# V transposes ahead of the P*V products, and the attention result behind the operand work, in an interleaved attention loop

**Trace summary.** How to read it: one execution, slowest core, us unless ns; L and a number is a source line. 1 busy time by engine, 2 the same in 40 slices (tenths; PEclk the granted TensorE clock), 3 DMA queues, 4 the chain that set the end, 5 groups by cost and what they waited for, 6 DMA issues and landing times. The chain is left out here.

```text
span 4300.9 us, 48720 instructions
## 1 busy us (share of the span) xinstructions
PE 3941.1 (92%) x19562; PEld 3224.4 (75%) x19562; DVE 1837.2 (43%) x3076; ACT 1383.9 (32%) x2082; POOL 1422.2 (33%) x644
## 2 busy tenths in 40 slices
PE   6999998999989999899997888899999879999998
PEld 4777766777777776777765777789999668876886
DVE  4544445644554444374354556331111555543113
ACT  3223334332332333432233444231111334443222
POOL 1225543655422453355550110122222100023442
PEclk9999999999999999999998998899999889999999
DMA  2123332444321233234431000112221100012332
GB/s 86 56 61 103 110 91 66 127 127 129 103 61 57 88 116 92 75 118 132 127 109 34 25 25 20 40 44 59 64 64 56 51 15 15 14 50 69 94 97 74
DMA packets 544397, 316.69 MB, mean 74 GB/s; under 512 B 35828, under 2 KB 517167, under 8 KB 544175
## 3 DMA queue, kind: packets, MB, share of 16 engines
q1 hardware_dynamic: 543903, 312.53, 24.6%
q10 hardware_dynamic: 272, 1.05, 0.1%
HBM read 311.44 MB, written 2.10 MB: 73 GB/s over the span
## 5 line engine op out<-in xcount | busy, mean ns | idle before, releaser
L443 POOL TENSOR_TENSOR wlo<-wraw,whi 128x1024 fp32r<-128x1024 f32 (+5 forms) x640 | 1422.0, 2228 | 2843.6 <-ACT whi L436 2842.3
L459 PE MATMUL acc<-hh,whi 128*128 128x512 f32 (+2 forms) x2744 | 1071.7, 391 | 71.0 <-POOL wlo L443 32.8
L461 PE MATMUL acc<-hh,wlo 128*128 128x512 f32 (+2 forms) x2744 | 1040.0, 379 | 0.0
L460 PE MATMUL acc<-hl,whi 128*128 128x512 f32 (+2 forms) x2744 | 1038.2, 378 | 0.0
L436 ACT ACTIVATE whi<-wraw 128x1024 fp32r<-128x1024 f32 (+5 forms) x640 | 625.9, 980 | 866.2 <-DMA wraw<-in_ffn_w 263.4
L459 PEld LDWEIGHTS acc<-hh,whi 128*128 128x128 f32 x2744 | 522.4, 190 | 212.7 <-POOL wlo L443 54.8
L460 PEld LDWEIGHTS acc<-hl,whi 128*128 128x128 f32 x2744 | 523.0, 191 | 91.0 <-issue 11.8
L461 PEld LDWEIGHTS acc<-hh,wlo 128*128 128x128 f32 x2744 | 522.1, 190 | 85.8
L1358 DVE TENSOR_TENSOR t<-acc,sq 128x768 f32<-128x768 f32 (+1 forms) x44 | 36.3, 825 | 501.6 <-PE acc L461 501.6
L459 PE MATMUL ob<-hh,whi 128*128 128x512 f32 (+2 forms) x576 | 219.9, 382 | 20.6 <-DVEq L764 20.1
L660 DVE TENSOR_SCALAR y<-acc 128x512 f32<-128x512 f32 (+1 forms) x80 | 59.6, 745 | 356.4 <-PE acc L461 356.4
(11 more groups left out here) (367 smaller groups left out, 6043.4 us busy)
## 6 DMA issues: line engine op xcount, KB each, us to landing
wraw<-in_ffn_w SPq DMA_DIRECT2D x120, 512.0 KB, 3.7
wraw<-in_w_in SPq DMA_DIRECT2D x102, 512.0 KB, 3.7
wraw<-in_ada_w SPq DMA_DIRECT2D x96, 512.0 KB, 3.9
wraw<-in_w_up SPq DMA_DIRECT2D x88, 512.0 KB, 3.9
wraw<-in_w_down SPq DMA_DIRECT2D x32, 512.0 KB, 4.3
wraw<-in_w_out SPq DMA_DIRECT2D x16, 512.0 KB, 4.1
wraw<-in_w_mkv SPq DMA_DIRECT2D x16, 512.0 KB, 4.0
wraw<-in_ab_w_in SPq DMA_DIRECT2D x14, 512.0 KB, 3.7
```

The lines of the kernel that those rows point to most:

```text
L443: e.tensor_tensor(wlo[0:rows, s, a:b, 0:w], wraw[0:rows, s, a:b, 0:w], whi[0:rows, s, a:b, 0:w].bitcast(F32), ALU.subtract).then_inc(lo_re ...
L459: e.matmul(o, wh, xh, start=first, stop=False)
L460: e.matmul(o, wh, xl, start=False, stop=False)
L461: return e.matmul(o, wl, xh, start=False, stop=last)
```

**Timings so far.**

- median of 3 runs: 4302.7 us
- the profiled execution: 4302.7 us, span 4300.9 us
- TensorE matmul busy: 3941.1 us (92%)
- VectorE, ScalarE, GpSimd busy: 1837.2, 1383.9, 1422.2 us
- TensorE waits for the ScalarE copy ahead of P*V, in all: 48.8 us, 47 times
- TensorE waits for the release of `ob[1]` (L764), in all: 25.1 us, 51 times
- stage 2335 to 2695 us (grouped and differential), TensorE busy: 309.0 us
- stage 3515 to 3825 us (16 heads), TensorE busy: 289.7 us
- stage 640 to 710 us (part of a memory attention), TensorE busy: 61.4 us
- granted TensorE clock, whole kernel: 0.955

**Computes.**

```python
def mla_attend(q_nope, q_rope, kv_parts):
    logits = [(jnp.einsum('bqhd,bkhd->bhqk', q_nope, kn)
               + jnp.einsum('bqhr,bkr->bhqk', q_rope, kr)).astype(F32) * scale
              for kn, kr, _ in kv_parts]
    probs = joint_softmax(*logits)
    outs = [jnp.einsum('bhqk,bkhd->bqhd', p.astype(v.dtype), v) for p, (_, _, v) in zip(probs, kv_parts)]
    return functools.reduce(jnp.add, outs)
```

**Change tried.** In the program of TensorE the transposes of a V tile are issued ahead of the P*V products of item n-1 instead of behind them. In that of VectorE `result(n - 1)` is issued behind the lo halves or V copy of the job that ended in the last tick and behind `combine(n + 1)`, instead of ahead of both. Nothing else is changed; the instructions are the same ones.

```diff
@@ -853,6 +853,8 @@
                 if n + 1 < N:
                     ready(its[n + 1]["need"])
                     scores(n + 1)
+                if vt and not (wide and tick):
+                    values(vt)
                 if 1 <= n <= N:
                     t = its[n - 1]
                     ready(t.get("need_v", t["need"]))
@@ -863,8 +865,6 @@
                         mm = e.matmul(ob[0][:, 0:t["dv"]], sq[:, 0, j * P:j * P + P], vj, start=j == 0,
                                       stop=j == len(t["v"]) - 1)
                     mm.then_inc(s_pv, 1)
-                if vt and not (wide and tick):
-                    values(vt)
                 if 0 <= n < N:
                     t = its[n]
                     if len(t["maps"]) == 2:
@@ -1093,8 +1093,6 @@
                 if n + 1 < N:
                     for m in range(len(its[n + 1]["maps"])):
                         maxima(n + 1, m)
-                if 1 <= n <= N:
-                    result(n - 1)
                 if ends(before):
                     j, s = jobs[before[0]], slots[before[0]]
                     if j["kind"] in ("rope", "pool", "conv2") or j["kind"] == "plain" and j.get("rx"):
@@ -1120,6 +1118,8 @@
                 if n + 1 < N and len(its[n + 1]["maps"]) == 2:
                     combine(n + 1)
                     combs += 1
+                if 1 <= n <= N:
+                    result(n - 1)
                 if ends(tick):
                     j = jobs[tick[0]]
                     s = slots[tick[0]] = c.turn("slab") if wide else None
```

**Predicted.** TensorE, the busiest engine in the interleaved attention loops, was taken as the bound, with the change acting only through its gaps. 6 - 4 - 3 + 6 = +5 us on 4302.7, about 4307 us, 8 in 10 between 4292 and 4324.

**Outcome.** Change in run time: +1.1%.

The changed kernel takes 4354.9 us (median of 6 runs, 4350.52 to 4362.95), the kernel before 4306.0 us beside it (6 runs, 4297.61 to 4315.08). The ratio is 1.0114, with a 95% interval from 1.0096 to 1.0133: slower by 1.1%, where +5 us was forecast.

The account below looks back on a forecast made before the run.

Parts of the forecast that it names:

- The 16-head stage: V transposes of kv tiles put ahead of P*V make TensorE idle about 1.75 us; +0.4 us for 14 heads, +6 us.
- The grouped stage's V tiles: Grouped and differential stage: VectorE's V copy could start about 0.6 us earlier, shortening the projection wait; eight tiles, -4 us.
- The memory stages: Two memory stages: six V tiles whose VectorE copy could start earlier, holding the next projection back less; -3 us.
- Result behind combine: Differential steps: the moved result must fit in VectorE's 0.75 us wait; about 0.3 us lost per step, 24 steps, +6 us.
- The step that failed: Remaining stages of the interleaved loops: the long projections hide everything, so no cost or gain was added.
- A premise: Interleaved attention loops: TensorE is busiest, and the change pays or costs only through its small gaps waiting on ScalarE or VectorE.
- The forecast's other side: ScalarE's kv copies come sooner in most heads: all projection-buffer waits (25 us) vanish, 4285 us; faster by over 0.3%: 0.15.

**Why the prediction was wrong.**

**The outcome.** The change made the kernel 49 us slower (ratio 1.0114, interval 1.0096 to 1.0133); 4307 us, +5 us, was forecast. The main cause is the result's late place on VectorE, together with the lower TensorE clock that came with the idle gaps. The late result keeps `ob[0]` occupied, so that TensorE's P\*V products wait for its release: 31.7 us + 12.2 us of such waits, of which there were none before, while their waits for the ScalarE copy fell from 48.8 to 18.0 us. With VectorE's part alone the kernel took 4342.5 us (ratio 1.0094, 1.0065 to 1.0122). It lengthens the grouped and differential stage by 21.4 us, as the full change does there (21.3 us), and the dilated stages by about 5 us each (six profiled stages with the result moved behind the operand block averaged 186.3 us, ten with it in place there 180.9 us). TensorE's idle time is 16.0 to 16.4 us in each of those six and 13.7 to 14.2 us in each of the ten; the rest of the 5 us is busy time of the same matmuls. The second cause is the wait of the V transposes for the second ScalarE copy of a kv tile, in the 16-head stage, 12.7 us with both halves of the change. Given VectorE's part, TensorE's part adds 12 us in the medians, which the two intervals do not separate from zero by themselves; the stage times do show it (310.0 against 319.9 us). Taken the other way round, the halves do not rank like this: TensorE's part alone is the slowest of all (4360.2 us), for a reason given below.

**Half of it is clock.** Between the two profiled executions (51.5 us), TensorE idles 26.2 us more and takes 25.3 us longer for the same matmuls. 17.6 us of the latter are in the stages. The other 7.7 us are in code that did not change, and there the busy time varied from 2931.1 to 2953.4 us over nine kernels, so they may not belong to the change. That the low clock follows from the gaps was tested in the 16-head stage alone (below); for the other stages it is inferred.

**The 16-head stage: right in mechanism, too small.** The step said that the V transposes of a kv tile, put first, wait for ScalarE's second copy (kch), that TensorE then idles 1.75 us, and that this costs +6 us over 14 heads, net of the waits that it replaces. The gap was 1.87 to 1.89 us in ten heads and 2.22 to 3.16 us in four (28.6 us in all, where 14 times 1.75 us are 24.5 us), and the stage 12.7 us longer. TensorE's idle time rose by 10.9 us, and the same matmuls took 1.8 us more with the granted clock at 0.91 instead of 0.93. Even this is a price in company: alone, the same move made the stage 47.5 us longer.

**The grouped stage's V tiles: seen in the row, not in the time.** The step said that VectorE copies a V tile earlier, so that the wait for the projection buffer behind it gets shorter, -4 us. Behind the V tile that the forecast was read from, this wait did fall from 0.83 to 0.22 us. But the transposes did not do this by themselves: with them alone it was 1.27 us, with VectorE's part alone 0.62 us. VectorE's result waits for P\*V, which is now later, so the V copy is early only where the result no longer stands ahead of it. In the time nothing came of it: the stage took 349.9 us with the transposes alone (348.1 before), 369.5 us with VectorE's part alone and 369.4 us with both. With the transposes first and the result behind the V copy only, not behind the lo halves and combine, it took 336.8 us, but 10.2 us of those 11.3 us are busy time at a clock of 0.96 instead of 0.93, and only 1.1 us are idle time.

**The memory stages: near the forecast.** -3 us was forecast, and they became 1.1 and 1.5 us shorter. That is within what a stage varies by itself (below). With the transposes alone they were not shorter (50.0 and 49.5 us against 48.4 and 49.4 us); with the result behind the V copy as well they took 47.4 us each, 1.0 and 2.0 us less than before.

**Result behind combine: right in size, by luck.** The step said that the result, moved behind combine in a differential step, must fit into 0.75 us ahead of the next maximum, so that VectorE loses 0.3 us per step, +6 us (24 times 0.3 us are 7.2 us). With the result behind combine only, the stage was 7.4 us longer. The path was another: P\*V waited 19.9 us for the release of `ob[0]`, which the step does not name, and TensorE's waits for ScalarE ahead of the next scores fell from 17.3 to 14.7 us.

**The step that failed** is the sentence that ended this term: that in the remaining stages the long projections hide everything, and with it the silence on the result's other new place. The result also moved behind the lo half of each finished Q or K tile, and that was given no price. There VectorE first waits for ScalarE's hi copy (1.69 us in one such step) and then computes the lo half (0.69 us), and P\*V idles 2.80 us for `ob[0]` instead of 1.86 us for a ScalarE copy. Before, the result was done within that wait for ScalarE. With the result behind this place (the operand block: the lo half or V copy) but ahead of combine the kernel took 4332.2 us (ratio 1.0066, 1.0045 to 1.0087), 27 us for this place alone; with the result behind combine alone it took 4312.2 us (ratio 1.0036, 1.0022 to 1.005), and with both 37 us more than before. The projections of the dilated stages did not hide it: in each of them P\*V waited for the result three times, 6.9 us in all, and in the first of them its waits for a ScalarE copy fell by 4.7 us in return (7.4 to 2.7 us). In the grouped and differential stage the two places of the result together cost 21.4 us, more than one by one (5.9 and 7.4 us); the idle time adds up (4.1 and 7.9 us, 12.4 us together), the clock's part does not.

**A premise failed with it:** that the change pays or costs only through TensorE's gaps. The forecast gave the clock behind a gap no price, and half of the loss in the profiled executions is the same matmuls taking longer.

The forecast's other side, that kch comes sooner in most heads than in the one read, is ruled out: no head waited less than 1.87 us. Its 4285 us also does not follow from the 25 us of waits that it names (4302.7 - 25.1 = 4277.6 us).

Why a second region for the next product would need another bank: the kernel makes P\*V wait because the next product writes the same columns of `ob[0]`. The Trainium skill, "PSUM — Partial Sum Buffer", section "PSUM bank collisions raise a hardware error", says that two engines may not access one bank of the same partitions at the same time. By that rule a second half of the same bank would not have lifted the wait. No run here shows it.

**The clock, tested.** With TensorE's part alone the kernel took 4360.2 us, the 16-head stage 354.7 us instead of 307.2 us, at a granted clock of 0.85 instead of 0.93: 18.7 us more idle time, and 28.8 us more for the same matmuls. Filling the wait for kch with six matmuls per head, whose result nobody uses, left the order of all other work as it was, and the V transposes still started only when kch was there; it brought the stage to 318.7 us and a clock of 1.00, and the kernel to 4318.4 us. TensorE's idle time fell by 8.6 us only, while the matmuls that both kernels have took some 49 us less (an estimate: 316.4 us busy against 289.0 us, of which 14 x 1.55 us are filler). So in that kernel the low level, 1.2 GHz, which followed idle gaps of about 1.9 us, cost more than the gaps. The Trainium skill, "TensorE: Matmul & The Clock Gate", section "What's actually happening", says that the clock is throttled by default and that TensorE's activity releases it; the granted clocks of 0.50 and 1.00, and the filler's effect, agree.

**Why the halves don't add up.** With the transposes ahead of P\*V and the result in its old place, VectorE waits for the later P\*V before it copies V, and the projection buffer is released late: a second gap in each head, 9.0 us in the 16-head stage. Putting the result behind the V copy only removed these waits, left those for kch at 27.5 us, and brought the stage from 354.7 to 317.1 us: 8.9 us less idle time and 28.7 us less busy time. VectorE's part contains this repair, and in the stage times that is why the full change (319.9 us there) costs less than TensorE's part alone (354.7 us).

**What stays open.** Which gaps are followed by the low level, and for how long, is not known: 3 us after one gap of 1.9 us and 14 us after the next. Nor is it why the unchanged code between the stages varied. The stretch between the second dilated and the second memory stage took 314.6 to 329.4 us in the nine kernels, with an idle time of 20.7 to 22.4 us and a granted clock of 0.99 to 0.94. This makes up 4.9 of the 8.8 us that lie there in the full change. With the V transposes moved for plain v tiles only, the kernel was 12 us slower (ratio 1.0028, 1.0013 to 1.0044), and 8.7 us of the profiled execution's 15.1 us are such busy time between the stages. A stage without any change also varies: the two dilated stages took from 178.8 to 183.7 us in kernels in which their instructions and order are the same, with the granted clock between 0.95 and 0.92. So differences of some 3 us in one profiled stage are not read as an effect here, and each stage time is from one execution.

**What to carry to other kernels.**

Before moving an instruction behind others in an engine's queue, list every wait that it then stands behind, in each kind of step, and ask who waits for the buffer that it frees; an instruction that ran inside another's wait was free, and behind that wait it is not. When two queues are reordered together, price each pair of places: here each half was harmful alone, one half repaired part of the other, and the transposes together with only the small part of the move that belonged with them (the result behind the V copy) were neutral, 1.0012 (0.9997 to 1.0028). And where TensorE is the busiest engine, price an idle gap with the clock that may fall behind it, read from stretches of the trace, not by its length alone; and split the change of a stage into TensorE's idle and busy time before naming a wait as its cause.

**What the runs showed of the hardware.**

With TensorE's V transposes moved alone, idle gaps of about 1.9 us once per head in the 16-head stage were followed by stretches at the lower clock level, of about 3 us after one and about 14 us after the next; the same matmuls took 316.4 us in place of 287.6 us. With the gap filled to 0.48 us, the granted clock was 1.00 over the whole stage, though TensorE idled 29.7 us in it, more than in the kernel before (19.6 us at 0.93), in waits of at most 1.2 us where those had been up to 2.1 us. 84 added matmuls made the kernel 42 us faster than without them (4360.2 to 4318.4 us; ratios to the kernel before 1.0128 and 1.0053, intervals 1.01 to 1.0156 and 1.0032 to 1.0073).

In code that is the same in all nine kernels, outside the stages, TensorE's idle time was 251.8 to 254.0 us and its busy time 2931.1 to 2953.4 us: the times of the kernels differ there by the granted clock, and hardly by waits.
